# Spreading 72 modulation units over a two-block transformer kernel, and mixing the branches chunk by chunk

## What was changed

One table, `SITES`, now says where each of the 72 units runs, in one order for both layers. Three run in each of eight norm gaps (24), after the norm's statistics have been read and before the first units of the next phase; two a slot, one in the last, in block 1's attention (22 instead of 36); eight in block 2's middle phases, around the Fourier products and ahead of the attention; and one a pair in block 2's attention (18 instead of 36). Their loads are put behind the second unit of the phase that follows the gap, behind the gates units in the slots, and behind the `uq` and `out` units in block 2. Each group of twelve units is finished (scales and gates) as soon as its last unit is there. Besides, the sum of the last branch, its rounding and the first output unit go chunk by chunk (eight chunks instead of two halves), the loops over chunks and contraction are interleaved there, and VectorE's `wlo` for the next unit stands behind the third tile of a branch instead of ahead of the first.

```diff
-MOD_HALF = MOD_UNITS // 2
-MOD_AHEAD = 24
 MOD_GROUP = MOD_UNITS // 3
 SLOT_GATES = (3, 3, 3, 3, 2, 2)
-SLOT_MODS = 3
+SLOT_MODS = (2, 2, 2, 2, 2, 1)
+GAP_MODS = 3
+MID_MODS = ((2, 2, 1), (2, 1))
+PAIR_MODS = ((1,) * 12, (1, 1, 1, 1, 1, 1, 0, 0))
...
+def mod_sites():
+
+    sites = []
+    for l in range(DEPTH):
+        if l:
+            sites.append((("gap", f"1.{l}.glu"), GAP_MODS))
+        sites += [(("slot", l, k), n) for k, n in enumerate(SLOT_MODS)]
+        sites.append((("gap", f"1.{l}.up"), GAP_MODS))
+    for l in range(DEPTH):
+        sites += [(("gap", f"2.{l}.{name}"), GAP_MODS) for name in ("ffn1.up0", "in")]
+        sites += [(("mid", l, k), n) for k, n in enumerate(MID_MODS[l])]
+        sites += [(("pair", l, k), n) for k, n in enumerate(PAIR_MODS[l])]
+        if l < DEPTH - 1:
+            sites.append((("gap", f"2.{l}.ffn2.up0"), GAP_MODS))
+    given, at_u = {}, 0
+    for key, n in sites:
+        given[key] = [divmod(u, MOD_UNITS) for u in range(at_u, at_u + n)]
+        at_u += n
+    assert at_u == DEPTH * MOD_UNITS
+    return given
+
+
+SITES = mod_sites()
+
+
 def mod_order():
 
     given = {}
-    for l in range(DEPTH):
-        for k in range(len(SLOT_GATES)):
-            after = gates_block1(k)[-1] + 1
-            for u, g in zip(mods_block1(l, k), (after, after, after + 1)):
-                behind = (f"1.{l}.gates", g) if g < 16 else (f"1.{l}.branch", g - 16)
-                given.setdefault(behind, []).append((0, u))
-    for l in range(DEPTH):
-        given[(f"2.{l}.out", 0)] = [(1, u) for us in mods_block2(l) for u in us]
+    for key, us in SITES.items():
+        if key[0] == "gap":
+            behind = [(key[1], 1)] * len(us)
+        elif key[0] == "slot":
+            _, l, k = key
+            gates_ = gates_block1(k)
+            use = gates_ if k not in (0, 3) else []
+            use = (use + [gates_[-1]] * len(us))[:len(us)]
+            behind = [(f"1.{l}.gates", g + 1) if g < 15 else (f"1.{l}.branch", g - 15) for g in use]
+        elif key[0] == "mid" and key[2] < len(MID_MODS[key[1]]) - 1:
+            behind = [(f"2.{key[1]}.uq", 0)] * len(us)
+        else:
+            behind = [(f"2.{key[1]}.out", 0)] * len(us)
+        for lu, at_ in zip(us, behind):
+            given.setdefault(at_, []).append(lu)
     return given
-
-
...
-            for l, us in ([(0, mods_block1(l, k)) for l in range(DEPTH) for k in range(len(SLOT_GATES))]
-                          + [(1, us) for l in range(DEPTH) for us in mods_block2(l)]):
-                bank = stat
-                free = sum(done)
-                given.update({(l, u): (bank, e, free) for e, u in enumerate(us)})
-                done.append(len(us))
+            given, free = {}, 0
+            for key, us in SITES.items():
+                bank = op_ if key[0] == "mid" else stat
+                given.update({lu: (bank, e, free) for e, lu in enumerate(us)})
+                free += len(us)
             return given
...
             for ph in phases:
-                head = ph.n if any(ph.mods.values()) else 0
+                given = [j for j in range(ph.n) if ph.mods[j]]
...
-                for j in range(1, BRANCHES):
+                for j in range(1, BRANCHES - 1):
                     for m in range(0, DC, 4):
                         pool.wait_ge(s_accfree, ph.t0 + DC * j + m + 4)
                         if j > 1:
-                            pool.wait_ge(s_mix, 6 * l + 2 * (j - 2) + m // 4 + 1)
+                            pool.wait_ge(s_mix, 12 * l + m // 4 + 1)
                         pool.tensor_tensor(gates[:, m:m + 4, :], gates[:, m:m + 4, :], gates[:, DC * j + m:DC * j + m + 4, :],
                                            ALU.add).then_inc(s_mix, 1)
+                pool.wait_ge(s_mix, 12 * l + 4)
+                for m in range(DC):
+                    j = BRANCHES - 1
+                    pool.wait_ge(s_accfree, ph.t0 + DC * j + m + 1)
+                    pool.tensor_tensor(gates[:, m, :], gates[:, m, :], gates[:, DC * j + m, :], ALU.add).then_inc(s_mix, 1)
 
             pool.wait_ge(s_accfree, by_name[f"1.{DEPTH - 1}.up"].t0)
...
+            def gap_mods(name):
+
+                pe.wait_ge(s_flat, n("norm"))
+                for lu in SITES["gap", name]:
+                    mod_unit(*lu)
+
...
                     norm(norm_x(1, ("g_mix", l), h1_hi, h1_lo))
+                    gap_mods(nm + "glu")
                 first_units(nm + "glu", h1_hi, h1_lo, SEQ, 1)
...
-                    late = mods_block1(l, k)
-                    if k not in (0, 3):
-                        mod_unit(0, late.pop(0))
+                    late = list(SITES["slot", l, k])
+                    if k not in (0, 3) and late:
+                        mod_unit(*late.pop(0))
                     unit(nm + "gates", gates_[1], None, h1_hi, h1_lo, SEQ, plain(256))
                     if k == 0:
                         rotate(l, 5)
                     if k == 3:
                         norm(norm_conv(l))
                     if len(gates_) == 3:
-                        if k not in (0, 3):
-                            mod_unit(0, late.pop(0))
+                        if k not in (0, 3) and late:
+                            mod_unit(*late.pop(0))
                         unit(nm + "gates", gates_[2], None, h1_hi, h1_lo, SEQ, plain(256))
                     if k == 0:
...
-                    for u in late:
-                        mod_unit(0, u)
+                    for lu in late:
+                        mod_unit(*lu)
                 n("job", len(pairs))
...
-                pe.wait_ge(s_mixlo, 2 * (l + 1))
-                for j in range(4):
+                ph = by_name[nm + "out"]
+                pe.wait_ge(s_lo, ph.s0 + 1)
+                pe.wait_ge(s_accfree, ph.t0 - 2)
+                for k in range(DC):
+                    pe.wait_ge(s_mixlo, DC * l + k + 1)
+                    for m in range(2):
+                        cols = slice(k * 256 + m * P, k * 256 + m * P + P)
+                        wh, wl = (w[:, ph.s0 % 2, cols] for w in (whi, wlo))
+                        bank = bank_of(ph, 0, m)[:, 0:SEQ]
+                        pe.matmul(bank, wh, h1_hi[:, k, :], start=(k == 0), stop=False)
+                        pe.matmul(bank, wh, h1_lo[:, k, :], start=False, stop=False)
+                        ins = pe.matmul(bank, wl, h1_hi[:, k, :], start=False, stop=(k == DC - 1))
+                        if k == DC - 1:
+                            ins.then_inc(s_acc, 1)
+                for j in range(1, 4):
                     unit(nm + "out", j, None, h1_hi, h1_lo, SEQ, plain(256))
                 norm(norm_x(1, ("g_ffn", l), h1_hi, h1_lo))
+                gap_mods(nm + "up")
                 first_units(nm + "up", h1_hi, h1_lo, SEQ, 1)
                 for j, i in steps(pe, FC, 2):
...
 
                 def ffn(name, nseg, norm_spec):
                     norm(norm_spec)
+                    if ("gap", name + ".up0") in SITES:
+                        gap_mods(name + ".up0")
                     first_units(name + ".up0", h2_hi, h2_lo, nseg * SEQ, nseg)
...
                 norm(norm_mod(l, 1, 2))
+                gap_mods(nm + "in")
                 T = SEQ if last else 512
...
+                    for lu in SITES["mid", l, seg]:
+                        mod_unit(*lu)
                     pe.wait_ge(s_f1e, 2 * f + 2)
                     if f:
...
+                for lu in SITES["mid", l, 1 if last else 2]:
+                    mod_unit(*lu)
+                pairs = pairs_block2(last)
                 pe.wait_ge(s_roped, rope2_done(l, 1))
                 pe.wait_ge(s_f1e, 2 * n("four"))
...
-                    here = mine[k] if k < len(pairs) else []
                     if k + 1 < len(pairs):
                         pair_scores(k + 1, pairs[k + 1])
                     if 0 <= k - 2 < len(pairs):
                         pair_weigh(k - 2, pairs[k - 2])
                     if 0 <= k - 1 < len(pairs):
                         pair_turn(k - 1, pairs[k - 1])
-                    for u in here:
-                        mod_unit(1, u)
+                    for lu in SITES.get(("pair", l, k), []):
+                        mod_unit(*lu)
                 n("job", len(pairs))
                 pe.wait_ge(s_olo, n("job"))
...
-                for c in range(2):
-                    act.wait_ge(s_mix, 6 * l + 5 + c)
-                    copy(h1_hi[:, 4 * c:4 * c + 4, :], gates[:, 4 * c:4 * c + 4, :], scale=0.5).then_inc(s_mixhi, 1)
+                for c in range(DC):
+                    act.wait_ge(s_mix, 12 * l + 5 + c)
+                    copy(h1_hi[:, c, :], gates[:, c, :], scale=0.5).then_inc(s_mixhi, 1)
...
-                    act.wait_ge(s_mod, mods_ready)
+                def ffn(name, nseg, spec, s_i, after, after_ph):
+                    act.wait_ge(s_mod, 3 * l + s_i + 1)
                     round_norm(spec)
                     T = nseg * SEQ
...
-            def mod_out(l, us):
-
```

(112 more changed lines are left out.)

## The program it belongs to

```python
# first block, per layer
h = rmsnorm(x, g_mix); proj = h @ w_in              # 1024 -> 6656, of which 4096 are gates
branch = einsum('bsnc,ncd->bsnd', ys, w_branch)     # four branches of 256 channels
mixed = sum_n(sigmoid(gate_pre + gate_b) * branch)
x = x + mixed @ w_out
x = x + conv_ffn(rmsnorm(x, g_ffn))
# second block, per layer (x and context alike)
m = (silu(c) @ w_mod + b_mod).reshape(9, 1024)      # w_mod: 1024 x 9216, 37.7 MB a layer
xs = xs + 0.5 * m[2] * ffn1(modulate(rmsnorm(xs), m[0], m[1]))
xs = xs + m[5] * mix(modulate(rmsnorm(xs), m[3], m[4]))   # Fourier, convolution, attention
xs = xs + 0.5 * m[8] * ffn2(modulate(rmsnorm(xs), m[6], m[7]))
```

## Baseline

| | before |
| --- | --- |
| median of 3 runs | 2856.56 us (2851.97 to 2856.76) |
| the profiled execution's own time | 2862.43 us |
| its span | 2860.6 us |
| TensorE matmul busy | 2633.6 us (92%) |
| VectorE busy | 1476.4 us (52%) |
| ScalarE busy | 1037.4 us (36%) |
| GpSimd busy | 71.1 us (2%) |
| read from HBM | 391.16 MB, 137 GB/s over the span |
| mean granted TensorE clock | 0.965 of full speed |
| chain that ended last | PE 83%, DVE 6%, ACT 4%, issue 3%, DMA 3% |

### Its profile

The page is one execution under the profiler, slowest core; times in us unless marked ns, Lnnn a source line. Parts: engine busy times, 40 slices in busy tenths (PEclk is TensorE's granted clock), DMA queues, the critical chain, the costliest instruction groups (busy, mean ns, idle before and its releaser), DMA issues.

```text
span 2860.6 us, 47515 instructions
## 1 busy us (share of the span) xinstructions
PE 2633.6 (92%) x19887; PEld 2299.1 (80%) x19887; DVE 1476.4 (52%) x2139; ACT 1037.4 (36%) x1403; POOL 71.1 (2%) x97
## 2 busy tenths in 40 slices
PE   6988799998979999999999899999999999888998
PEld 5878799887878987888877577888878888777998
DVE  5664677676557755333443435333353333545655
ACT  4434355443435643222233333222232222344333
POOL 3000200100020000000000000000000000000000
PEclk9999899999989999999999899999999999999999
DMA  7468455746855563243333662243232332447473
GB/s 202 134 192 254 128 159 150 212 133 206 236 161 164 167 172 95 76 117 89 95 87 91 207 193 76 78 119 94 85 94 85 112 96 76 117 108 230 137 199 96
DMA packets 613718, 394.81 MB, mean 138 GB/s; under 512 B 47819, under 2 KB 609671, under 8 KB 613285
## 3 DMA queue, kind: packets, MB, share of 16 engines
q1 hardware_dynamic: 609552, 383.03, 46.0%
q0 software_dynamic: 2960, 7.75, 1.1%
q10 hardware_dynamic: 1029, 1.47, 0.1%
HBM read 391.16 MB, written 1.05 MB: 137 GB/s over the span
## 4 chain that ended last, share of the span: by engine, by line
PE 83%; DVE 6%; ACT 4%; issue 3%; DMA 3%; DVEq 1%; ACTq 0%; POOL 0%
PE acc L890 11%; PE acc L892 10%; PE acc L891 10%; PE scores L890 6%; PE scores L892 6%; PE scores L891 6%; DVE wlo L1770 3%; PE acc L930 3%; PE acc L932 3%; PE scores L932 3%; PE scores L931 3%; PE scores L930 3%; PE acc L931 3%; DMA raw<-in_w_mod_dram 3%; ACT whi L1315 2%
## 5 line engine op out<-in xcount | busy, mean ns | idle before, releaser
L1315 ACT ACTIVATE whi<-raw 128x2048 fp32r<-128x2048 f32 (+2 forms) x336 | 567.5, 1690 | 882.2 <-PE acc L892 241.1
L1770 DVE TENSOR_TENSOR wlo<-raw,whi 128x2048 fp32r<-128x2048 f32 (+2 forms) x315 | 651.8, 2070 | 329.3 <-ACT whi L1315 328.5
L890 PE MATMUL acc<-h_hi,whi 128*128 128x256 f32 (+1 forms) x2116 | 689.2, 326 | 33.9 <-DVE h_lo L2100 12.4
L891 PE MATMUL acc<-h_lo,whi 128*128 128x256 f32 (+1 forms) x2116 | 676.8, 320 | 0.0
L892 PE MATMUL acc<-h_hi,wlo 128*128 128x256 f32 (+1 forms) x2116 | 676.3, 320 | 0.0
L890 PEld LDWEIGHTS acc<-h_hi,whi 128*128 128x128 f32 x2116 | 407.4, 193 | 74.7 <-DVE h_lo L2100 12.9
L891 PEld LDWEIGHTS acc<-h_lo,whi 128*128 128x128 f32 x2116 | 407.5, 193 | 29.1 <-issue 1.7
L892 PEld LDWEIGHTS acc<-h_hi,wlo 128*128 128x128 f32 x2116 | 406.8, 192 | 27.2
L890 PE MATMUL scores<-h_hi,whi 128*128 128x256 f32 (+1 forms) x928 | 309.5, 333 | 0.0
L892 PE MATMUL scores<-h_hi,wlo 128*128 128x256 f32 (+1 forms) x928 | 309.3, 333 | 0.0
L891 PE MATMUL scores<-h_lo,whi 128*128 128x256 f32 (+1 forms) x928 | 309.3, 333 | 0.0
(11 more groups left out here) (293 smaller groups left out, 3468.6 us busy)
## 6 DMA issues: line engine op xcount, KB each, us to landing
raw<-in_ffn_w_in_dram SPq DMA_DIRECT2D x176, 512.0 KB, 5.0
raw<-in_w_mod_dram SPq DMA_DIRECT2D x72, 1024.0 KB, 5.9
raw<-in_w_in_dram SPq DMA_DIRECT2D x62, 1024.0 KB, 5.6
raw<-in_w_up_dram SPq DMA_DIRECT2D x88, 512.0 KB, 4.7
raw<-in_ffn_w_out_dram SPq DMA_DIRECT2D x64, 704.0 KB, 4.6
raw<-in_w_down_dram SPq DMA_DIRECT2D x32, 704.0 KB, 4.7
raw<-in_w_out_dram SPq DMA_DIRECT2D x16, 1024.0 KB, 6.0
raw<-in_w_branch_dram SPq DMA_DIRECT2D x16, 512.0 KB, 10.0
```

What stands on the lines that cost most here:

```text
L890: pe.matmul(bank, wh, hi[:, c0 + k, 0:width], start=(k == 0), stop=False)
L891: pe.matmul(bank, wh, lo[:, c0 + k, 0:width], start=False, stop=False)
L1315: return act.activation(out_, in_, ACT.Copy, **kw)
L1770: dve.tensor_tensor(wlo[:, s % 2, 0:el], raw[:, slot, 0:el], f32(whi[:, s % 2, 0:el]), ALU.subtract).then_inc(s_lo, 1)
```

## On the chip

| | before | after |
| --- | --- | --- |
| median | 2856.66 us (4 runs, 2851.97 to 2864.48) | 2763.27 us (4 runs, 2761.33 to 2765.39) |
| span of the profiled execution | 2860.6 us | 2763.6 us |
| TensorE busy | 2633.6 us (92%) | 2595.5 us (94%) |
| read from HBM | 391.16 MB | 391.16 MB |
| mean granted TensorE clock | 0.965 | 0.980 |

What follows compares the result with a forecast made beforehand. TensorE was taken to bound the kernel, except in slots and pairs crowded with modulation units, where the weight stream sets the pace. Terms -52 - 34 + 8 + 4 - 9 = -83 us gave 2774 us, within 2742 to 2818.

Steps and rivals of the forecast that it cites:

- The slots of block 1: Block 1's attention slots: seven of 18 units fewer per layer at 209 GB/s, counted as 26 us a layer, 52 saved.
- The pairs of block 2: Block 2's attention pairs: 12 and 6 units fewer, limited by TensorE's own work; 26 and 8 us, 34 saved together.
- The gaps: Eight norm gaps: three moved units each outlast the waiting there, adding 1 us a gap, 8 in all.
- The middle units: Block 2's middle phases: the eight units moved there add 4 us.
- The mix: Chunked branch mix: takes some 9 us off the 12.4 that the output projection waits for its rounded input.
- The way to a slower time: Slots and pairs keep pace; gap units at half clock delay next weights, some 8 us a gap: about 2920 us; slower 0.04.

## Review

### Why the prediction was right in its time, and which of its steps were not

**The main cause.** The 72 modulation units cost about 99 us where they stood and about 16 where they stand now; the chunked mix saves another 10 to 16. With the loads and the matmuls of all units cut to an eighth, the old kernel fell from 2861.5 to 2762.7 us and the new one from 2763.3 to 2747.0. The 15.7 us between the two kernels with light units lie where the mix is: from the first branch product to the norm behind the output projection they differ by 16.0 us. With the units put back into their old places and all else of the change kept, the kernel took 2849.1 us against 2861.2 for the old one beside it, so 12 us less by the medians and 10 by the ratio (5 to 14). The change as a whole took 93 us off (2856.66 to 2763.27). The forecast was 83 less, 2774 us, in a range of 2742 to 2818.

The terms of the forecast against the profiled execution of each kernel (us, both layers together; these two executions lie 97 us apart):

| part | forecast | before | after | change |
| --- | --- | --- | --- | --- |
| block 1's slots | -52 | 323.3 | 269.2 | -54 |
| block 2's pairs | -34 | 155.9 | 116.2 | -40 |
| branches, mix and output projection | -9 | 136.8 | 118.5 | -18 |
| all else (eight gaps, middle phases) | +12 | 2244.6 | 2259.7 | +15 |

**The slots of block 1: 52 us forecast, 54 measured.** From the score products that open the first slot to the first branch product they went from 165.4 to 134.5 us in the first layer and from 157.9 to 134.7 in the second. The amount was right; the reason was not, so the amount was luck. The prediction took the stream's 209 GB/s for the pace and counted what seven units fewer save at that rate. With the loads cut to an eighth the old slots gave back only 18 and 16 us; the new slots still stream at 201 GB/s, and TensorE's waits for these loads fell from 38.1 to 0.6 us. What cost was loads that were issued late. In one wait of the trace before, two were issued together once raw buffers came free; the first unit could start 5.1 us later, TensorE stood still for 4.81 us, and the unit behind ran at half clock (1.93 us instead of 1.0). Ahead of that wait the stream moved 349 GB/s for 5 us, and behind it 30 and then none, so the mean of 209 was no limit. The kernels with loads and matmuls both cut show what the crowding cost: 18 units took 35.0 and 25.2 us of a layer's slots, and 11 units in their new places take 5.3 and 4.8. Fewer units a slot and an earlier place of their loads in the queue came together; a kernel with one and not the other was not tried, so their shares stay open.

**The pairs of block 2: 34 forecast, 40 measured** (104.1 to 70.8 and 51.8 to 45.4 us). Bandwidth was the wrong reason here too: with the old pairs' matmuls cut and the loads whole, the stream rose to 308 GB/s. Cutting matmuls gave 26 us in the first pairs, cutting loads 11. Work and clock, not bytes, were most of it: twelve units of 1.0 to 1.1 us account for some 13 of 33 us and idle time for another 6 (12.3 to 6.1 us). The other 14 fit the clock, 0.84 before and 1.00 after: the old busy time of 91.8 us would be 77 at 1.00 (an estimate from these two figures).

**The gaps: 8 us of cost forecast, 1 us in each.** The forecast let the three units overrun the gap, and they do: up to the first product behind, the eight gaps are 9.1 us longer than before, by 0 to 3.9 each. The even price is what was wrong. By the end of the two first weight units behind the gap, six of the eight cost nothing, and cutting the matmuls of all 24 units took only 1.6 us off the kernel. The forecast left out that the time is won back behind the gap: in block 1's first gap through the clock (82 matmuls in the 9 us behind it instead of 64 with the units cut). The clock doesn't always give time back: ahead of block 2's second FFN, where the gap did not grow, 29 matmuls ran in 9 us either way, at full clock (1.00) with waits for VectorE's rounded input, at 0.74 without. Two gaps bear the whole price. One, ahead of the second layer's FFN in block 1, costs 3.6 us: TensorE pauses for 3.21 us in the midst of the units, and the profile shows no releaser.

The other, ahead of block 1's second layer, costs 8.8 us: from its norm to the second layer's first attention slot 82.6 us became 91.4. There the next phase has only two units, and the weights that follow queue behind three modulation units in the ring of four. The chain of waits (start us, us, what):

```profile
519.10 1.15 DVE wlo L1840
520.27 13.59 DMA raw<-in_w_in_dram
533.88 1.92 ACT whi L1366
535.82 2.30 DVE wlo L1822
```

The load is issued at 520.27, when the last `wlo` of the two units has freed a buffer, and it lands 13.59 us later; TensorE waits 7.8 us for that weight's `wlo`, against 1.6 before. Before, these loads were issued ahead of the norm, and the first three landed in 4.9 to 5.1 us. The 13.59 us were still 12.54 with the modulation loads at an eighth of their bytes, so those bytes are not what makes the load slow. What else moved then are GpSimd's own transfers for the second layer (1184 KB and sixteen of 64 KB, issued from 513.4 to 523.8 us): from 520 to 530 us the DMA engines were busy throughout (share 1.00) and moved 194 GB/s, against 371 in the 5 us before. Before the change these transfers came after the first of those loads had landed. That the later place in the queue put the weights onto GpSimd's transfers is read from the traces; neither moving this gap's units alone nor moving GpSimd's transfers was tried.

**The middle units: 4 forecast.** From the norm ahead of the middle phase to the first pair, the first layer of block 2 kept its length (134.6 and 134.4 us) and the second grew by 2.7 (98.6 to 101.3).

**The mix: 9 forecast, 18 measured in its stretch, 10 (5 to 14) to 16 in the kernel.** From the first branch product to the norm behind the output projection it went from 67.6 to 59.3 us in the first layer and from 69.2 to 59.2 in the second. The forecast counted only the 12.4 us that the output projection waited for its rounded input. Besides, the branch products' waits for VectorE fell from 15.9 to 6.8 us, and the clock of the stretch rose from 0.87 to 0.94; 9.3 us of new waits ahead of the later output units took some of it back. The new mix ends with GpSimd's eight additions in a row, 8.62 us in the chain of waits, so it is GpSimd that sets its end now.

**The way to a slower time** had three parts: slots and pairs that keep their pace, gaps at half clock, and weights of the next phase delayed in each gap, some 8 us each. The first did not come. Of the second the opposite came: the clock in one gap of block 2 rose from 0.79 to 1.00, and in seven of eight gaps the first product behind is faster than before. The third came true in one gap of eight, at 8.8 us.

**What was luck.** The total came within 10 us of the forecast although the stream was not the pace, the mix gained more than its term, and two gaps bore a price that was forecast for eight.

### What to carry to other kernels

Work that needs no result of the chain around it belongs into the engine's idle time: in six of eight norm gaps three units cost nothing, while the same units in a busy stretch cost their wait and their work. Before a rate in GB/s is taken for a limit, cut the bytes and look, and look at it in short stretches; here the waits came from loads issued late, and the same stream ran at 308 GB/s when asked. And what is queued in a ring ahead of a gap delays the weights behind it, most of all where the next phase is short and another engine's transfers run at that time.

### What the runs showed of the hardware

Cutting TensorE's work in an otherwise thin stretch did not shorten it: the new kernel's twelve pairs took 70.8 us with a whole unit of 64 matmuls in each (granted clock 1.00; 70.7 in the kernel with only the gaps' matmuls cut) and 73.8 us with an eighth of matmuls and loads (0.81, one profiled execution). In a gap of block 2, three whole units left a matmul behind it at 0.39 us, an eighth of them at 0.63.

The Trainium skill, "TensorE: Matmul & The Clock Gate", Part 1, says that half speed is the default state and that activity lifts it; the traces agree, with 0.79 in the old gap of block 2 and 1.00 in the new. The same page of the Trainium skill, section "HAM oscillation — how this bites in real kernels", tells of DMA waits between groups of matmuls that send the clock back; the trace before agrees, with 0.50 for the unit behind a wait of 4.81 us.
